# A feed-forward's last turn taken by thirds of the tokens, with the first third's next norm moved ahead of the last down products

## The diff under test

The last turn's second inner block and its down products are now taken third by third: gate, up and down of one third, then of the next. Since there are two slots, the four weight tiles of these steps are loaded and split once for each third, three times in all. The tile of squares moves from TMP to MIX, and bank 5 of the first mean becomes bank 6. The first third's mean (`f_stat(0)`) stands before the last third's gate products; its gain, root and residual, and in layer 0 the squares of the new residual, their mean (`x_stat(0)`) and the next norm, stand between the last third's up and down products on the three engines. `f_squares(1)` now follows the last third's weight splits (and `x_high(0)` in layer 0); `f_stat(2)` of layer 0 is moved behind the next layer's first `opening`.

```diff
@@ -396,10 +396,13 @@
     MEM_KV = MIX[:, 14 * ROW + 2560 + MEM:14 * ROW + 2560 + MEM + 4 * 512].rearrange("p (b t) -> p b t", b=4)
 
 
-    SQF = tflat[:, 0:DB * CW].rearrange("p (b t) -> p b t", b=DB)
+    def squares_of_third(c):
+
+        return MIX[:, 0:DB * T].rearrange("p (b t) -> p b t", b=DB)[:, :, chunk(c)]
+
     F_RMS = [SIDE[:, T + 2 + c % 2 * CW:T + 2 + (c % 2 + 1) * CW] for c in range(CH)]
     X_RMS = [SIDE[:, T + 2 + 2 * CW:T + 2 + 3 * CW], tflat[:, DB * CW:(DB + 1) * CW], SIDE[:, T + 2 + 2 * CW:T + 2 + 3 * CW]]
-    X_BANK, F_BANKS = 6, (5, 7, 7)
+    X_BANK, F_BANKS = 6, (6, 7, 7)
     DOWN_BANKS = [6, 7, 0, 1, 2, 3, 4, 5]
 
 
@@ -584,10 +587,14 @@
             split_back(*range(40, 48))
             gate_up_weights(1)
             down_weights(0)
-            with e.Fori(1, FB // 2) as i:
+            with e.Fori(1, FB // 2 - 1) as i:
                 for f in range(2):
                     gate_up_weights(i * 2 + f)
                 down_weights(i * 2)
+            gate_up_weights(FB - 2)
+            for c in range(CH):
+                gate_up_weights(FB - 1)
+                down_weights(FB - 2)
 
             if l < DEPTH - 1:
                 w8(0, io["w_in"], l + 1, R0 + 3 * R_WIDTH)
@@ -785,6 +792,7 @@
             for c in range(CH):
                 e.wait_ge(S("fsq_ready"), 1)
                 e.sem_inc(S("fsq_ready"), -1)
+                SQF = squares_of_third(c)
                 pool_settled(e.tensor_tensor(SQF[:, 0:4, :], SQF[:, 0:4, :], SQF[:, 4:8, :], ALU.add))
                 pool_settled(e.tensor_tensor(SQF[:, 0:2, :], SQF[:, 0:2, :], SQF[:, 2:4, :], ALU.add))
                 pool_settled(e.tensor_tensor(F_RMS[c], SQF[:, 0, :], SQF[:, 1, :], ALU.add))
@@ -864,12 +872,10 @@
 
         x_stat(0)
         for l in range(DEPTH):
-            if l == 0:
-                opening(0, 0)
-                x_stat(1)
-            else:
-                x_stat(1)
-                opening(0, 0)
+            opening(0, 0)
+            if l > 0:
+                f_stat(2)
+            x_stat(1)
             opening(0, 1)
             opening(1, 0)
             x_stat(2)
@@ -1537,17 +1543,36 @@
                 dense8(0, 0, "gate_psum")
                 dense8(1, 3, "up_psum")
 
-            def down(last=False):
+            def down():
 
                 for c in range(CH):
                     e.wait_ge(S("g_ready"), 1)
                     e.sem_inc(S("g_ready"), -1)
-                    by_block = last and c == CH - 1
-                    for i in range(2 * DB):
-                        k, m = (i % 2, i // 2) if by_block else (i // DB, i % DB)
-                        if c == 0 and i in (0, DB):
-                            e.wait_ge(S(f"w_ready{k}"), 1)
-                            e.sem_inc(S(f"w_ready{k}"), -1)
+                    for k in range(2):
+                        for m in range(DB):
+                            if c == 0 and m == 0:
+                                e.wait_ge(S(f"w_ready{k}"), 1)
+                                e.sem_inc(S(f"w_ready{k}"), -1)
+                            b = DOWN_BANKS[m]
+                            if k == 0:
+                                claim(b)
+                            for w, g in ((WH, GH), (WL, GH), (WH, GL)):
+                                ins = e.matmul(bank(b, 0, CW), w[:, k, m * P:(m + 1) * P], g[:, k, chunk(c)],
+                                               start=(k == 0 and w is WH and g is GH), stop=(k == 1 and g is GL))
+                            if k == 1:
+                                ins.then_inc(S("down_psum"), 1)
+                            elif m == DB - 1 and c == CH - 1:
+                                ins.then_inc(S("w0_used"), 1)
+
+            def down_third(c):
+
+                for k in range(2):
+                    e.wait_ge(S(f"w_ready{k}"), 1)
+                    e.sem_inc(S(f"w_ready{k}"), -1)
+                    if k == 1:
+                        e.wait_ge(S("g_ready"), 1)
+                        e.sem_inc(S("g_ready"), -1)
+                    for m in range(DB):
                         b = DOWN_BANKS[m]
                         if k == 0:
                             claim(b)
@@ -1556,10 +1581,8 @@
                                            start=(k == 0 and w is WH and g is GH), stop=(k == 1 and g is GL))
                         if k == 1:
                             ins.then_inc(S("down_psum"), 1)
-                        elif m == DB - 1 and c == CH - 1:
+                        elif m == DB - 1:
                             ins.then_inc(S("w0_used"), 1)
-                        if by_block and i == 3:
-                            f_stat(0)
 
             first_gate_up()
             gate_up()
@@ -1568,13 +1591,18 @@
                 for f in range(2):
                     gate_up()
                 down()
-            for f in range(2):
-                gate_up()
-            down(last=True)
+            gate_up()
+            for c in range(CH):
+                if c == CH - 1:
+                    f_stat(0)
+                dense8(0, 0, "gate_psum", chunks=(c,))
+                dense8(1, 3, "up_psum", chunks=(c,))
+                if c == CH - 1 and l < DEPTH - 1:
+                    x_stat(0)
+                down_third(c)
             f_stat(1)
-            if l < DEPTH - 1:
-                x_stat(0)
-            f_stat(2)
+            if l == DEPTH - 1:
+                f_stat(2)
         barrier(e, "pe")
 
 
@@ -2333,20 +2361,25 @@
                 e.sem_inc(S("r2_ready"), -1)
                 e.wait_ge(S("fsq_free"), 1)
                 e.sem_inc(S("fsq_free"), -1)
-                settled(e.activation(SQF, R2[:, :, chunk(c)], ACT.Square))
+                settled(e.activation(squares_of_third(c), R2[:, :, chunk(c)], ACT.Square))
                 give(e, "fsq_ready")
 
-            def gains_out(c):
-                for b in range(DB):
-                    at = G_AT + FFN_POST * DB + b
-                    ins = e.activation(R2[:, b, chunk(c)], R2[:, b, chunk(c)], ACT.Copy, scale=PRM[:, at:at + 1])
-                ins.then_inc(S("gained"), 1)
-
-            def down_split(s):
+            def gains_out(c, *halves):
+                for h in halves:
+                    for b in range(4 * h, 4 * h + 4):
+                        at = G_AT + FFN_POST * DB + b
+                        ins = e.activation(R2[:, b, chunk(c)], R2[:, b, chunk(c)], ACT.Copy, scale=PRM[:, at:at + 1])
+                if 1 in halves:
+                    ins.then_inc(S("gained"), 1)
+
+            def used(s):
                 e.wait_ge(S(f"w{s}_used"), 1)
                 e.sem_inc(S(f"w{s}_used"), -1)
-                if l < DEPTH - 1:
-                    split(s)
+
+            def inner_high(c):
+                e.wait_ge(S("gu_ready"), 1)
+                e.sem_inc(S("gu_ready"), -1)
+                copy(GH[:, 1, chunk(c)], TMP[:, 1, chunk(c)]).then_inc(S("gh_ready"), 1)
 
             def new_squares(c):
                 if l < DEPTH - 1:
@@ -2356,23 +2389,45 @@
                         x_squares(c, h)
 
             half(0)
-            half(1)
+            for c in range(CH):
+                if c == 1:
+                    f_squares(0)
+                elif c == 2:
+                    roots_ahead()
+                    root(F_RMS[0], F_BANKS[0])
+                silu(c)
+                split(0)
+                if c == CH - 1 and l < DEPTH - 1:
+                    new_squares(0)
+                    roots_ahead()
+                    root(X_RMS[0], X_BANK)
+                inner_high(c)
+                used(1)
+                split(1)
+                if c == CH - 1 and l < DEPTH - 1:
+                    x_high(0, 0, 1, 2, 3)
+                if c == 1:
+                    gains_out(0, 0)
+                if c < CH - 1:
+                    used(0)
+                    split(0)
+                    if c == 1:
+                        gains_out(0, 1)
+                    used(1)
+                    split(1)
+            f_squares(1)
+            used(0)
+            if l < DEPTH - 1:
+                split(0)
+            gains_out(1, 0, 1)
+            used(1)
+            if l < DEPTH - 1:
+                split(1)
             roots_ahead()
-            f_squares(0)
-            gains_out(0)
-            f_squares(1)
-            root(F_RMS[0], F_BANKS[0])
-            gains_out(1)
             root(F_RMS[1], F_BANKS[1])
-            new_squares(0)
             f_squares(2)
-            down_split(0)
-            down_split(1)
-            if l < DEPTH - 1:
-                root(X_RMS[0], X_BANK)
-                new_squares(1)
-                x_high(0, 0, 1, 2, 3)
-            gains_out(2)
+            gains_out(2, 0, 1)
+            new_squares(1)
             root(F_RMS[2], F_BANKS[2])
             if l < DEPTH - 1:
                 root(X_RMS[1], X_BANK)
@@ -3078,13 +3133,12 @@
                 if f == 1:
                     give(e, "g_ready")
 
-            def inner(c):
```

(39 more changed lines are left out.)

## The computation

```python
D_MODEL, SEQ, DEC_SEQ, DEPTH, D_FF = 1024, 1024, 32, 2, 2816

def rms_norm(x, g):
    y = x * lax.rsqrt(jnp.mean(x * x, axis=-1, keepdims=True) + RMS_EPS)
    return y * g

def swiglu(h, w_gu, w_dn):
    gu = h @ w_gu
    return (jax.nn.silu(gu[..., :D_FF]) * gu[..., D_FF:]) @ w_dn

def layer(x, ...):
    m = token_mix(rms_norm(x, ng[NORM_MIX_PRE]), ...)          # opens with h @ w_in
    x = x + rms_norm(m, ng[NORM_MIX_POST])
    x = x + rms_norm(cross_attend(rms_norm(x, ng[NORM_X_PRE]), ...), ng[NORM_X_POST])
    f = swiglu(rms_norm(x, ng[NORM_FFN_PRE]), w_gu, w_dn)
    return x + rms_norm(f, ng[NORM_FFN_POST])
```

## Where the time went without the edit

| | |
|---|---|
| time before, median of 3 runs (lowest to highest) | 3893.13 us (3891.42 to 3903.47) |
| the profiled execution's own time | 3900.95 us |
| its span in the trace | 3899.1 us |
| mean granted TensorE clock | 0.941 |
| TensorE matmul busy | 3522.6 us, 90% |
| VectorE busy | 1769.8 us, 45% |
| ScalarE busy | 1297.6 us, 33% |
| GpSimd busy | 201.8 us, 5% |

### Profiler output for the unedited kernel

One profiled execution on the slowest core, in us unless ns is written; L12 is line 12 of the kernel. 1 busy time (PEld: TensorE's weight loads), 2 busy tenths in 40 slices (PEclk: granted clock), 3 DMA queues, 4 the chain that ended last, 5 costly groups with the idle time before them and its releaser, 6 DMA issues. The chain is left out here.

```text
span 3899.1 us, 84157 instructions
## 1 busy us (share of the span) xinstructions
PE 3522.6 (90%) x32590; PEld 3256.5 (84%) x32590; DVE 1769.8 (45%) x2675; ACT 1297.6 (33%) x2505; POOL 201.8 (5%) x258
## 2 busy tenths in 40 slices
PE   6998799988979999999889988998789799999996
PEld 5988477777869999999879875777688699999995
DVE  3264465535563333433442645564355634333335
ACT  3344444333552111111333444442335411111113
POOL 0121000000000000000201210000100000000002
PEclk9999698989999999999989987999899899999998
DMA  2222300137621111111122322001475111111111
GB/s 89 74 88 93 95 22 27 75 112 247 218 76 44 43 46 46 45 46 43 48 70 65 94 98 73 27 27 75 156 252 184 55 49 48 44 43 48 48 43 56
DMA packets 244033, 305.28 MB, mean 78 GB/s; under 512 B 27769, under 2 KB 197233, under 8 KB 242833
## 3 DMA queue, kind: packets, MB, share of 16 engines
q1 hardware_dynamic: 224656, 229.93, 18.6%
q0 software_dynamic: 19072, 71.14, 5.0%
HBM read 228.91 MB, written 65.63 MB: 76 GB/s over the span
## 5 line engine op out<-in xcount | busy, mean ns | idle before, releaser
L816 PE MATMUL PS<-HH,WH 128*128 128x352 f32 (+2 forms) x3536 | 1170.2, 331 | 53.9 <-PEq L800 53.9
L816 PE MATMUL PS<-HH,WL 128*128 128x352 f32 (+2 forms) x3536 | 1147.3, 324 | 0.0
L816 PE MATMUL PS<-HL,WH 128*128 128x352 f32 (+2 forms) x3536 | 1145.9, 324 | 0.0
L816 PEld LDWEIGHTS PS<-HH,WH 128*128 128x128 f32 x3536 | 675.6, 191 | 70.9 <-issue 67.1
L816 PEld LDWEIGHTS PS<-HH,WL 128*128 128x128 f32 x3536 | 675.0, 191 | 2.1 <-issue 0.6
L816 PEld LDWEIGHTS PS<-HL,WH 128*128 128x128 f32 x3536 | 673.1, 190 | 0.0
L2392 DVE TENSOR_TENSOR WL<-WRAW,WH 128x1024 fp32r<-128x1024 f32 x192 | 235.2, 1225 | 661.5 <-DVEq L2391 661.4
L1585 ACT CAST WH<-WRAW 128x1024 fp32r<-128x1024 f32 x220 | 230.6, 1049 | 663.6 <-ACTq L1594 605.4
L1555 PE MATMUL PS<-GH,WH 128*128 128x352 f32 x1056 | 340.3, 322 | 0.0
L1555 PE MATMUL PS<-GH,WL 128*128 128x352 f32 x1056 | 339.7, 322 | 0.0
L1555 PE MATMUL PS<-GL,WH 128*128 128x352 f32 x1056 | 339.7, 322 | 0.0
(11 more groups left out here) (336 smaller groups left out, 4932.2 us busy)
## 6 DMA issues: line engine op xcount, KB each, us to landing
WRAW<-in_w_gate_up SPq DMA_DIRECT2D x88, 512.0 KB, 3.8
W<-split_dram SPq DMA_DIRECT2D x48, 512.0 KB, 4.5
WRAW<-in_w_down SPq DMA_DIRECT2D x44, 512.0 KB, 3.4
WH<-split_dram SPq DMA_DIRECT2D x40, 512.0 KB, 3.8
WL<-split_dram SPq DMA_DIRECT2D x40, 512.0 KB, 4.6
WRAW<-in_w_in SPq DMA_DIRECT2D x38, 512.0 KB, 3.8
split_dram<-WH POOLq DMA_DIRECT2D x28, 512.0 KB, 5.3
split_dram<-WL POOLq DMA_DIRECT2D x28, 512.0 KB, 6.0
```

Source lines behind the costliest of these rows:

```text
L816: ins = e.matmul(out, lhs(k, wp), rhs(k, xp), start=first, stop=(k == n - 1 and xp == 1))
```

## Measured

Run time stayed within half a per cent, up by 0.41%.

The changed kernel took 3910.51 us (median of 9 runs, 3906.14 to 3919.87) beside 3894.56 us for the kernel before (9 runs, 3887.17 to 3903.47): a ratio of 1.0041, 95% interval 1.0028 to 1.0054, so slower by 16 us. The profiled execution has a span of 3908.7 us at a mean granted clock of 0.945 (0.941 before).

What follows compares the result with a forecast made beforehand. The prediction took the chain of squares, GpSimd sums, mean, root and residual at the layer ends as the bound, not TensorE. Two layer ends at 5 + 5 us gave about +10 us, 3904 us, range 3884 to 3920.

Steps and rivals of the forecast that it cites:

- The path and its pace: Layer ends: squares, GpSimd sums, mean, root, residual bind, one third after another, not TensorE; last mean in layer 1 76 us.
- 5 us for each layer end: Last mean in layer 1 and second third's next norm in layer 0 come later, both on the path: about +10 us.
- Added splits mostly under products: 8 added weight splits a layer, 1.05 us each on ScalarE with a low part on VectorE, lie mostly under products.
- two thirds of about 17 us: Layer end, from the start of the last inner block's gate products: two thirds this long bring the last gates to 35 us.
- The two prices that the forecast did name: VectorE's first-third residual (about 7 us) precedes the last third's low parts; the second third's squares come behind its splits.
- The gain that was named: Layer ends: the first third's norm, and in layer 0 its next norm, no longer follow the down products; no separate size.
- The other way that it weighed: Early norm clears VectorE and ScalarE without queueing; each layer end 8 us earlier, about 3877 us; over 0.3% faster given 0.15.

## Looking back

### Why the prediction came near in size, and where its reasons failed

**The cause of the measured outcome.** The change made the kernel 16 us slower (3910.5 beside 3894.6 us). In the two layer ends it lost 10.9 us, because the last turn hands its weights over three times. With the eight repeated loads and splits of each layer left out (two of the thirds then multiply with whatever tiles the slots hold), and every order of the change kept, the last root of layer 1 came 7.55 us earlier (69.2 us after the start of the thirds instead of 76.7; 72.0 before the change), and the next norm of layer 0's second third 6.86 us earlier (89.8 instead of 96.7; 90.6 before). So in the two ends the repeated hand-over costs 14.4 us, and the new order by itself gains 3.5 us: the changed kernel loses 10.9. That kernel without the repeats ran at 0.9976 of the time before (0.9965 to 0.9987), about 9 us faster; 3.5 of these are the gain in the two ends, and the rest is left for stretches that no edit touches. The load, the high part, the low part and TensorE's wait were left out together, so how the cost divides among them is not shown.

**How it costs.** The kernel before split the weights of the last down products while TensorE was still at gate and up products, and TensorE waited for no weight there. By thirds, a tile can be split only when the third before has let go of its slot: high part 1.05 us on ScalarE, low part 1.23 us on VectorE, then TensorE. TensorE waited 8.2 us for weights and inner tiles in layer 1's last turn, 1.5 us without the reloads. 4.7 of the 8.2 are the last third's first down tile: its low part stood behind the first third's residual in VectorE's order. The other engines fell behind as well: the second third's sums were done at 36.8 us instead of 32.2, the first root, which stands behind them on ScalarE, came at 37.9 instead of 33.0, the first third's residual began at 39.5 instead of 34.5, and the last third's multiply, behind that residual and a low part, came at 48.6 instead of 42.0. The second third's squares, placed behind the last splits, began at 50.8 us instead of 43.3, and the second root, last squares and last root all followed 7.55 us late.

**The path and its pace: near.** The forecast took the chain of squares, GpSimd's sums, mean, root and residual for the limit, and put the second squares at 51 us in layer 1 and 61 in layer 0, the last mean of layer 1 at 76, and the next norm of layer 0 at 96. Measured: 50.8, 60.3, 75.1 and 96.7. It added 5 us for each layer end; its own figures, 70 to 76 and 90 to 96, make 6 each, so 3905 us. Measured were 4.7 and 6.1.

**"Added splits mostly under products": wrong.** This step failed. It gave the eight splits no term in the sum, and handing them over is the cost: 14.4 us in the two ends. Only the forecast's two thirds of about 17 us hold something beyond their products, which at 3.78 us take 15.1; it does not say what. Measured, the second third's multiply came 18.7 us after the first third's in layer 1, and 16.1 without the reloads. So the forecast times came out near partly by luck: an allowance without a name stood in for part of the hand-over. The two prices that the forecast did name, both kept in the kernel without the reloads, left the ends 3.5 us shorter than before the change. Nor was the loss undone by taking them out of the changed kernel:
- The early residual of the first third (7 us on VectorE ahead of the last low parts) was named as a price. With it and the next norm put back behind the last sums, the last sums of layer 1 came 4.6 us earlier, but the last root only 1.4 us and layer 0's norm 0.03 us. Part of the gain went to GpSimd's last add of the second squares, which then ran beside that residual: 2.09 us instead of 0.93.
- The second squares behind the last splits were named as the other. With the squares alone put ahead, they began 7.7 us earlier in layer 1, and the last root came 1.75 us later, because GpSimd's adds of these squares then met VectorE's low part: 3.74 us instead of 1.23. With two of the three adds left out as well, the low part took 1.51 us and the last root came 3.7 us earlier, 1.9 below the changed kernel and 2.8 above the kernel before.
- With the squares put ahead and the residual and norm put back, so with little left but the thirds, the two ends still lost 4.2 and 9.5 us; part of that is again VectorE beside GpSimd's adds (a low part of 2.27 us).

**The gain that was named: it came, and was paid for ahead of it.** The forecast said the first third's next norm would no longer follow the down products. Before the change that norm stood in the way of layer 0's last root. The last mean was done at 1952.5 us, but ScalarE still had the norm's high parts to make, for which it waited for VectorE's norm, and the last gains behind them. VectorE's norm and ScalarE's last root, before, then the last root after:

```profile
1953.65 4.06 DVE L2404 SCALAR_TENSOR_TENSOR R<-R,PRMS,SIDE 128x352 f32<-128x352 f32 x8 [0.45 <-DVEq L2401]
...
1962.36 0.53 ACT L1619 ACTIVATE SIDE<-PS,CST 128x352 f32<-128x352 f32 x1
...
1958.82 0.56 ACT L1647 ACTIVATE SIDE<-PS,CST 128x352 f32<-128x352 f32 x1 [1.28 <-ACTq L1646]
```

After the change the last root came 0.1 us behind its mean (done at 1958.7), and from the start of the last mean to the second third's norm it took 10.6 us instead of 20.4. But the early norm then stood on the path of the last sums. With that norm alone put back, the last sums of layer 0 were done at 58.7 us instead of 71.3 and the last mean came at 75.9 instead of 86.0, from there to the second third's norm it took 20.4 us again, and that norm moved by 0.4 us in all, about as much as layer 1, untouched by that edit, moved (0.34).

**The size.** The forecast was 3904 us, 11 above the median it started from; measured was 16. It held a time within 0.3% about as likely (0.43) as a slower one (0.42); measured is 0.41% slower (0.28 to 0.54). The other way that it weighed, each end 8 us shorter, did not come even without the reloads: 2.8 and 0.7. The two ends account for 10.9 up to the points named above. In the two traces another 1.3 us lies behind these points: 0.4 up to the last third's norm of layer 0, and 0.9 from layer 1's last root to the end. That leaves about 4 us for the stretches whose instructions the change leaves alone: up to layer 0's last turn, and from layer 0's last norm to layer 1's last turn, together 3691.8 to 3718.5 us over all traces. The traces compared here had 3705.0 us in them before and 3702.4 after, and the profiled execution of the kernel before (3900.95 us) lay 6 us above that kernel's median, so one trace of each can't tell where the 4 us are. With the second third's squares alone put ahead the kernel was the slowest of all (3925.7 us), 15 us above the changed kernel; its ends were only 1.1 us longer, these stretches took 3718.5 us, and the mean granted clock from 2300 to 2600 us was 0.82, beside 0.86 in the kernel before. What moves these stretches was not tried and stays open.

### What to carry to other kernels

Here cutting a stage by columns brought its results earlier only with the weights kept. If they have to be loaded and split again for each part, count that chain (load, high part, low part, product) on the path and not beneath the products, above all where the engine that makes the low part has other work in line. Ask also what an early piece of work will delay where it is put: the first third's norm saved 9.8 us behind the last mean and made that mean 10.2 us later. And an order moved ahead to end one wait can start another on an engine that shares a resource: try it with that work taken out before trusting it.

### What the runs showed of the hardware

In these traces VectorE and GpSimd slow each other where VectorE takes both inputs from SBUF. VectorE and then GpSimd, the changed kernel, end of layer 1:

```profile
3879.45 1.63 DVE L3218 TENSOR_TENSOR R<-R,SIDE 128x1408 f32<-128x1408 f32 x1 [4.12 <-DVEq L2659]
3881.22 1.63 DVE L3219 TENSOR_TENSOR R<-R 128x1408 f32<-128x1408 f32 x1
3883.00 4.36 DVE L3218 TENSOR_TENSOR R<-R,SIDE 128x1408 f32<-128x1408 f32 x1
3887.50 2.86 DVE L3219 TENSOR_TENSOR R<-R 128x1408 f32<-128x1408 f32 x1
...
3870.26 3.24 POOL L796 TENSOR_TENSOR MIX<-MIX 128x1408 f32<-128x1408 f32 x1 [25.33 <-POOLq L794]
3873.67 1.70 POOL L797 TENSOR_TENSOR MIX<-MIX 128x704 f32<-128x704 f32 x1 [0.18 <-POOLq L790]
3875.55 0.93 POOL L798 TENSOR_TENSOR SIDE<-MIX 128x352 f32<-128x352 f32 x1 [0.18 <-POOLq L790]
3881.93 3.94 POOL L796 TENSOR_TENSOR MIX<-MIX 128x1408 f32<-128x1408 f32 x1 [5.45 <-POOLq L794]
3886.05 2.83 POOL L797 TENSOR_TENSOR MIX<-MIX 128x704 f32<-128x704 f32 x1 [0.18 <-POOLq L790]
3889.05 2.09 POOL L798 TENSOR_TENSOR SIDE<-MIX 128x352 f32<-128x352 f32 x1 [0.18 <-POOLq L790]
```

A multiply of the residual (L3218) takes 1.63 us alone and 4.36 beside GpSimd's adds, and the three adds take 8.9 us beside the residual, 5.9 beside VectorE's sums from PSUM. A low part, with both inputs in SBUF, takes 1.23 us alone, 2.23 beside the first third's adds, and 3.74 where a 3.35 us add had begun 0.70 us ahead of it; it ended 1.1 us after that add.

The Trainium skill, "SBUF — State Buffer", section "Who interferes with whom", states that VectorE instructions with two SBUF inputs contend with GpSimd instructions that read SBUF, that the one issued later blocks, and that those with at most one SBUF input, outside the 2-port modes, do not contend. The low part's 3.74 us, and the adds' 5.9 us beside sums with one input in PSUM, agree with it.
